# Attention scores of rounds 2 and 3 moved ahead of the second convolution unit, in a two-block transformer on one core

## What was changed

On TensorE `turn_probs(0)` no longer stands in the middle of the second `cells_b` unit but before it, and `scores(2)` comes right behind it; `scores(3)` moves out of the middle of the first value unit to a place before it. On ScalarE `exponential(2)` moves ahead of the evacuation of the `cells_b` banks; on VectorE `negmax(2)` moves ahead of the `split`. The amount of work is the same.

```diff
-            def unit_by_channel(cells, pool_bank, first, last, mid=None):
+            def unit_by_channel(cells, pool_bank, first, last):
 
                 pe.wait_ge(split_half[0], s.count(1))
                 for c in range(4):
-                    if c == 2 and mid is not None:
-                        mid()
                     if c == 2:
                         pe.wait_ge(split_half[1], s.count(1))
...
                 claim(2, 3)
                 cells_b = [(2, 0, 0), (2, T, P)]
                 unit_by_channel(cells_b, 3, True, False)
-                unit_by_channel(cells_b, 3, False, True, mid=lambda: turn_probs(0))
+                turn_probs(0)
+                scores(2)
+                unit_by_channel(cells_b, 3, False, True)
                 owner[2], owner[3] = dve_ready.at(("conv_b", L)), evac_a.at(("pool", L))
-                scores(2)
                 turn_probs(1)
+                scores(3)
                 claim(0, 1)
-                unit_by_token((0, 1), lambda c: c, True, False, mid=lambda: scores(3))
+                unit_by_token((0, 1), lambda c: c, True, False)
                 turn_probs(2)
...
                 exponential(1)
                 split()
                 probs_t(0)
+                exponential(2)
                 act.wait_ge(unit_used, s.count(-2))
                 for j in (4, 5):
                     ins = convolve(j, 2)
...
                    .then_inc(*evac_a.tick(("pool", L)))
                 probs_t(1)
                 split()
-                exponential(2)
                 exponential(3)
                 split()
                 probs_t(2)
...
                 convolve("conv_a", range(4), lambda j: j // 2)
-                split()
                 negmax(2)
+                split()
                 convolve("conv_b", (4, 5), lambda j: 2)
```

More of the change, by code:

```diff
@@ L2517, in _ @@
                 convolve("conv_a", range(4), lambda j: j // 2)
+                negmax(2)
                 split()
-                negmax(2)
                 convolve("conv_b", (4, 5), lambda j: 2)
```

## The program it belongs to

```python
def first_block(...):
    h = layer_norm(x, ln0_g, ln0_b)                    # 256 tokens x 1024
    for i in range(2):
        u = h @ w_in[i]
        y_hy = hyena_mixer(u[..., :768], ...)          # 3-tap convolution of u, then a long one by DFT
        y_att = diff_attention(q, k, v, ...)           # u[..., 768:2304]: 4 heads, 2 softmaxes each
        y_pool = pool_mixer(u[..., 2304:], ...)        # windowed means and small matmuls
        mix = jnp.concatenate([y_hy, y_att, y_pool], axis=-1) @ w_out[i]
        h = layer_norm(DN_ALPHA * h + mix, ln1_g[i], ln1_b[i])
        y_moe = hier_moe(h, ...)
        y_ple = jax.nn.sigmoid(h @ ple_wg[i] + ple_bg[i]) * (p[i] @ ple_wp[i])
        h = layer_norm(DN_ALPHA * h + y_moe + y_ple, ln2_g[i], ln2_b[i])
    return h

def one_block(qblk):                                   # inside diff_attention, 2 blocks of 128 queries
    s = jnp.einsum('bqhcd,bkhcd->bhcqk', qblk, k)
    pr = jax.nn.softmax(s, axis=-1)
    a = pr[:, :, 0] - lam * pr[:, :, 1]
    return jnp.einsum('bhqk,bkhe->bqhe', a, v)
```

## Where the time went without the edit

| | |
|---|---|
| time, median of 3 | 1643.76 us (1642.71 to 1648.71) |
| the profiled execution: its time, its span | 1648.71 us, 1646.6 us |
| TensorE busy, share of the span | 93% |
| VectorE busy | 80% |
| ScalarE busy | 62% |
| share of the chain that ended last: PE, DVE, ACT | 75%, 15%, 5% |
| granted TensorE clock over the span | 0.97 |
| the code that changes, layers 0 and 1 | about 72 to 105 us and 403 to 436 us |

### One profiled run, no edit

One profiled execution on the slowest core, in us unless ns is written; L12 is line 12 of the kernel. 1 busy time (PEld: TensorE's weight loads), 2 busy tenths in 40 slices (PEclk: granted clock), 3 DMA queues, 4 the chain that ended last, 5 costly groups with the idle time before them and its releaser, 6 DMA issues.

```text
span 1646.6 us, 21319 instructions
## 1 busy us (share of the span) xinstructions
PE 1526.4 (93%) x7238; PEld 1250.1 (76%) x7238; DVE 1315.6 (80%) x1949; ACT 1028.2 (62%) x1499; POOL 94.3 (6%) x185
## 2 busy tenths in 40 slices
PE   6999999979999999799969999998889879999998
PEld 4877877858778777678758888886777668888786
DVE  5767899877688997857668999888775669999887
ACT  3555677635546776556437777766575347777675
POOL 4002000030041000000200000000000200000000
PEclk9999999989999999999979999999899979999999
DMA  8435699865357998654519999988542419999985
GB/s 282 160 109 167 200 351 348 300 215 169 109 170 234 325 345 281 207 186 159 182 64 319 363 359 360 364 306 284 160 146 77 132 52 333 364 361 360 345 301 209
DMA packets 282590, 401.78 MB, mean 244 GB/s; under 512 B 15996, under 2 KB 220508, under 8 KB 282228
## 3 DMA queue, kind: packets, MB, share of 16 engines
q1 hardware_dynamic: 273636, 382.00, 68.4%
q0 software_dynamic: 8848, 18.43, 3.9%
HBM read 399.33 MB, written 1.05 MB: 243 GB/s over the span
## 4 chain that ended last, share of the span: by engine, by line
PE 75%; DVE 15%; ACT 5%; issue 2%; DMA 2%; DVEq 0%; SPq 0%; ACTq 0%; POOLq 0%
PE bank L629 21%; PE bank L631 20%; PE bank L630 20%; DVE w_lo_at L1981 5%; ACT w_hi_at L1423 2%; PE bank L646 2%; PE bank L771 2%; DMA raw_at<-in_moe_w_up_dram 1%; PE bank L798 1%; PE bank L940 1%; DVE uc_at L2483 1%; PE bank L745 1%; PE bank L746 1%; DVE x_at L2006 1%; PE bank L1343 1%
## 5 line engine op out<-in xcount | busy, mean ns | idle before, releaser
L1981 DVE TENSOR_TENSOR w_lo_at<-raw_at,w_hi_at 128x1024 fp32r<-128x1024 f32 (+1 forms) x730 | 852.7, 1212 | 84.8 <-ACT w_hi_at L1423 74.6
L1423 ACT ACTIVATE w_hi_at<-raw_at 128x1024 fp32r<-128x1024 f32 (+1 forms) x730 | 726.5, 1046 | 171.2 <-PE bank L631 124.2
L629 PE MATMUL bank<-w_hi_at,xs_hi_at 128*128 128x512 f32 x800 | 325.8, 407 | 21.3 <-DVE w_lo_at L1981 6.9
L631 PE MATMUL bank<-w_hi_at,xs_lo_at 128*128 128x512 f32 x800 | 317.1, 396 | 0.0
L630 PE MATMUL bank<-w_lo_at,xs_hi_at 128*128 128x512 f32 x800 | 314.8, 394 | 0.0
L629 PE MATMUL bank<-w_hi_at,t_hi_at 128*128 128x512 f32 (+3 forms) x528 | 210.8, 399 | 14.3 <-DVE t_lo_at L1988 8.5
L630 PE MATMUL bank<-w_lo_at,t_hi_at 128*128 128x512 f32 (+3 forms) x528 | 203.6, 386 | 0.0
L631 PE MATMUL bank<-w_hi_at,t_lo_at 128*128 128x512 f32 (+3 forms) x528 | 203.5, 385 | 0.0
L629 PEld LDWEIGHTS bank<-w_hi_at,xs_hi_at 128*128 128x128 f32 x800 | 152.1, 190 | 53.8 <-issue 15.7
L631 PEld LDWEIGHTS bank<-w_hi_at,xs_lo_at 128*128 128x128 f32 x800 | 151.9, 190 | 34.8
L630 PEld LDWEIGHTS bank<-w_lo_at,xs_hi_at 128*128 128x128 f32 x800 | 152.6, 191 | 30.8
(11 more groups left out here) (506 smaller groups left out, 1728.9 us busy)
## 6 DMA issues: line engine op xcount, KB each, us to landing
raw_at<-in_moe_w_dram SPq DMA_DIRECT2D x192, 512.0 KB, 5.4
raw_at<-in_moe_w_gate_dram SPq DMA_DIRECT2D x128, 512.0 KB, 5.5
raw_at<-in_moe_w_up_dram SPq DMA_DIRECT2D x128, 512.0 KB, 7.1
raw_at<-in_moe_w_down_dram SPq DMA_DIRECT2D x128, 512.0 KB, 5.8
raw_at<-in_w_in_dram SPq DMA_DIRECT2D x40, 512.0 KB, 6.4
raw_at<-in_a_w_in_dram SPq DMA_DIRECT2D x20, 512.0 KB, 4.6
raw_at<-in_w_out_dram SPq DMA_DIRECT2D x16, 512.0 KB, 4.3
raw_at<-in_ple_wg_dram SPq DMA_DIRECT2D x16, 512.0 KB, 5.2
```

The source lines that it names most:

```text
L629: pe.matmul(out, ah, bh, start=start, stop=False, skip_group_check=loose)
L631: return pe.matmul(out, al, bh, start=False, stop=stop, skip_group_check=loose)
L1423: act.activation(WH[:, s.part(), a], RAW[:, s.slot(), a], ACT.Copy).then_inc(hi_half[i], 1)
L1981: dve.tensor_tensor(WL[:, s.part(), a], RAW[:, s.slot(), a], WH[:, s.part(), a].bitcast(F32), ALU.subtract).then_inc(split_half[i], 1)
```

## Expected

TensorE was taken to set the pace around the change; three newly exposed waits less what is given back, 0.9 + 2.8 + 1.9 - 0.2 = 5.4 us a layer, about 10.8 us in all, gave 1654.5 us, between 1648.5 and 1660.

## Measured

New time over old: 1.0095, so slower.

| | before | after |
|---|---|---|
| time, median | 1644.97 us (1642.71 to 1648.71, 4 runs) | 1660.12 us (1659.37 to 1662.66, 4 runs) |
| ratio to before, 95% interval | | 1.0095 (1.0075 to 1.0115) |
| the profiled execution: its time, its span | 1648.71 us, 1646.6 us | 1656.81 us, 1654.4 us |
| granted clock over the span | 0.97 | 0.971 |

The account below looks back on a forecast made before the run.

Parts of the forecast that it names:

- The direction, and that TensorE leads: Around the change TensorE sets the pace and everything behind shifts as a whole; slower, chance 0.72.
- Wait for round 0's weights: Transposes of round 0, now before the second convolution unit, wait for a VectorE pair: about 0.9 us a layer.
- Wait for the copy behind the split: scores(2) needs bank 4, which ScalarE empties only behind its split: TensorE waits about 2.8 us a layer.
- Wait for the copy behind the evacuation: scores(3) needs bank 6, emptied 2.25 us after the second unit; transposes hide 0.4 us, leaving about 1.9 us a layer.
- What is given back: exp(2) and negmax(2) come earlier, but TensorE waited only about 0.2 us for round 2's weights: 0.2 us a layer back.
- The sum: Over both layers: 0.9 + 2.8 + 1.9 - 0.2 = 5.4 us a layer, about 10.8 us for two.
- The range: Whole kernel's time: between 1648.5 and 1660 us, around a forecast of 1654.5 us.
- The strongest way to the other side: VectorE is the real limit; earlier negmax(2) shortens the path to round 2's weights: near 1641 us; chance of faster 0.04.

## Afterwards

### Why the prediction was right in its waits and wrong in its size

The main cause of the measured slowdown: in each of the two layers TensorE now asks for VectorE's weights of round 0, for bank 4 and for bank 6 without other matmuls in front that cover the time, and waits idle for 0.9, 2.3 and 1.65 us (0.8, 2.4 and 1.65 in the second layer). Before, half units of the projection covered it. Behind this idle time part of the matmuls ran at half clock, which cost another 1.5 us a layer. With the new order on TensorE alone and the other engines as before, the kernel took 1661.4 us, 15.4 us over before, as much as with the whole change (1660.12 us, 15.15 over). With the changed kernel's copy out of bank 4 put ahead of ScalarE's split, and scores(3) put back into the middle of a unit, it took 1651.42 us, 5.4 us over before.

**The direction, and that TensorE leads: right.** The forecast was that nothing behind the change point would make up for TensorE's waits. The stretch from the first scores to the transposes of round 2 grew from 22.6 to 29.1 us in each layer, and in all seven changed kernels that were measured the change of the two stretches and the change of the medians agree within 2.2 us. The time from the end of the first stretch to the start of the second was the same, 308.33 us before and 308.38 us after. The Trainium skill (*Perfetto Trace Analysis*, Matmuls) advises rotating banks so that the copy out of one overlaps the next group's matmuls; the traces agree: before, half a unit of matmuls stood between the transposes into bank 4 or 6 and the next scores in that bank, and TensorE did not wait; after, nothing stood there, and it waited 2.3 to 2.4 and 1.65 us.

**Wait for round 0's weights: right.** The transposes of round 0 were to wait 0.9 us for VectorE. In the second layer they start 8.71 us after the first scores instead of the 7.78 us that the work ahead of them takes: 0.93 us.

**Wait for the copy behind the split: right.** scores(2) was to wait 2.8 us for ScalarE's copy out of bank 4. From the transposes to scores(2) it is 3.05 us, of which the transposes are 0.44: 2.6 us. With the copy ahead of the split the wait was 0.69 us.

**Wait for the copy behind the evacuation: right.** scores(3) was to wait 1.9 us for the copy out of bank 6. From the transposes of round 1 to scores(3) it is 2.24 us, with 0.41 for the transposes: 1.8 us. With scores(3) back in the middle of the unit it was gone, and the second layer's stretch 1.7 us shorter. The sum said nothing of the exponentials of round 2, which now stand in front of this copy. Leaving them out did no harm: they ended 2.61 us before the evacuation could start. With the copy out of bank 4 put ahead of the split, they did lengthen this wait in one layer, to 2.42 us.

**What is given back: a little small.** 0.2 us was to come back, as TensorE would no longer wait for round 2's weights. From scores(3) and the value unit, no longer cut in two, to the transposes of round 2 it was 6.69 us instead of 7.08: 0.4 us.

**The sum: wrong, one term was missing.** It was 5.4 us a layer, 10.8 us in all, with a time of 1654.5 us and at most 1660.0. It let everything behind the waits shift as a whole, with every matmul at the full clock, and put the clock at nothing without a reason. The waits, less what is given back, come to 5.0 us a layer. The other 1.5 us a layer, 3.0 of the 13.0 us that the stretches grew, is the clock: behind the idle time the granted clock of the second convolution unit was 0.77 instead of 1.00, and its matmuls of 256 columns started 0.22 us apart instead of 0.12. This was shown alone: with 16 matmuls that nobody reads put into the longest wait, which stayed as long as in the changed kernel (3.06 us between the same starts against 3.05), the clock stayed at 1.00, the stretch fell by 1.5 us in both layers, and the kernel took 1657.0 us, 8.7 over before. The Trainium skill (*TensorE: Matmul & The Clock Gate*, Terms) prices time at a lowered clock at its length times one minus the ratio, here half of it; for the 3.4 us at the lower level in that unit that is an estimate of 1.7 us, and the runs, with 1.5 us, are within 0.2 us of it.

**The range: too narrow.** The half clock behind TensorE's idle time came in some stretches and not in others, and the range had little room for it; the time lies just above its end. The measured 1660.12 us is 5.6 us above the forecast time: 3.0 us are the clock, 1.2 us are the median of the kernel before, which was 1643.76 us when the forecast was made and 1644.97 us with a fourth run, the waits were 0.8 us cheaper than forecast, and 2.2 us are not located. These 2.2 us lie between the 13.0 us of the stretches and the 15.15 us of the medians. The interval of the measurement, 12.3 to 18.9 us, holds both, and the median of the kernel before itself came out between 1645.0 and 1648.3 us in three sets of runs. So scatter can be all of it, but this is not shown.

**The strongest way to the other side: not what happened.** It would have given a time near 1641 us. It was that VectorE is the real limit, as the chain of waits runs over it, and that its earlier maximum of round 2 would shorten the path. ScalarE's and VectorE's new order alone made the kernel slower, 1653.85 us, 5.6 over before: the pulled-ahead exponentials stand in front of the copy out of bank 6, and scores(3) waited 2.3 to 2.4 us for it. Before, the transposes of round 2 started 0.47 us behind the last matmul of the value unit (424.92 and 425.39 us), where matmuls that follow each other there start 0.23 us apart. So TensorE waited about 0.2 us for round 2's weights, and an earlier VectorE was worth no more than that at this place, whatever the chain of waits says.

### What to carry to other kernels

When work on the leading engine is moved earlier, list for each moved piece what it waits for, find in the timeline when that ends, and subtract the new start: those differences were right to 0.2 us here. List too what each engine that frees a bank does first: ScalarE's exponentials, pulled ahead, cost 5.6 us with TensorE's old order and nothing with the new one. Then add the clock: if the new waits leave TensorE idle as long as here, 0.9 and 2.3 us, the matmuls behind them may run at half clock, so the range must hold the sum with and without it. In this kernel it paid to put scores behind half a unit of other matmuls, and the copy that frees their bank ahead of ScalarE's bulk work. Only the copy moved gave 12 us over before, only scores(3) moved gave 9, both gave 5.

### What the runs showed of the hardware that was not expected

The granted clock fell behind single waits of a few microseconds, and not always behind the same one. All of this is from one profiled execution of each kernel, with two layers in each. Idle times of 0.9 and then 2.3 us, with 0.66 us of transposes between them, were followed by half clock in both layers in each of the three kernels that had them unfilled. Idle times of 0.9 and 0.69 us were followed by it in one layer of four. A single wait of 2.3 to 2.4 us in the middle of a unit was followed by it in one layer of two, a wait of 2.42 us ahead of the value unit in the one layer that had it, and the 1.65 us wait in the same place in none of seven. So the same code had stretches of 24.8 and 26.4 us in its two layers. Which of two equal waits lowers the clock stays open. The Trainium skill (*TensorE: Matmul & The Clock Gate*, HAM oscillation — how this bites in real kernels) tells of matmuls that start cold behind a wait for DMA; here the waits were for VectorE's weights and ScalarE's copies, and matmuls started at half clock behind them too, 0.22 us apart instead of 0.12.
